# Strassen's seven products for the w_down product of a decoder layer's MLP

## The diff under test

In groups 0 to 2 of each pass the w_down product is done in two halves of two column blocks each (`j` and `j + 2`), and each half as seven products (phases m2, m5, m3, m1, m6, m4, m7) of quarters: 512 tokens by 1024 features by 512 columns, 32 matmuls into four banks. Group 3 stays. VectorE adds each product to one or two quarters of `acc`, two banks at a time. Sums of the hidden features are made by VectorE, into the places of the x sums of the pairs or in place; the x sums are saved to DRAM once a pass and loaded back for the next group by SyncE's queue. Of the five weight sums of a half VectorE makes one (`bdiff1`), GpSimd four (`bsums`), each in four pieces of 128x1024. The buffers `tmpr`, `ksT`, `lsum` and `rel_t` are laid out in two tiles that also hold the weight sums, and semaphores are shared among events of one engine. Core of the diff:

```diff
-    o.append(("wsum", 0, 3))
+    o += [("rsave",), ("wsum", 0, 3)]
...
-        if s < 3 or p == 0:
+        if s < 3:
+            o.append(("alate", s))
+            for j in range(2):
+                o += [("bdiff1", s, j), ("phase", s, j, "m2")] + ([("aboth", s)] if j == 0 else []) + [("phase", s, j, "m5"), ("phase", s, j, "m3")]
+                o += ([("adiff2", s)] if j == 0 else []) + [("phase", s, j, "m1")] + ([("adiff1", s)] if j == 0 else [])
+                o += [("phase", s, j, "m6"), ("phase", s, j, "m4")]
+                if j == 1:
+                    o.append(("wsum", s + 1, 0))
+                o.append(("phase", s, j, "m7"))
+        elif p == 0:
...
+        a_row1, a_both, a_row2 = r_both, r_low, r_high
+
+        def btile(p, s, j, i, k):
+
+            return slot(("wdn", p, s, j + 2 * k, i), 512)
+
+        b_spare = spare[:, :].rearrange("p (k n) -> p k n", n=512)
+        b_misc = misc[:, 0:4096].rearrange("p (k n) -> p k n", n=512)
+
+        goes_to = {"m2": [(1, 0, 1, None), (1, 1, -1, None)], "m5": [(0, 1, 1, None), (0, 0, -1, None)],
+                   "m3": [(0, 1, 1, "m5"), (1, 1, 1, "m2")], "m1": [(0, 0, 1, "m5"), (1, 1, 1, "m3")], "m6": [(1, 1, 1, "m1")],
+                   "m4": [(0, 0, 1, "m1"), (1, 0, 1, "m2")], "m7": [(0, 0, 1, "m4")]}
...
+                    ring += [("wdn", p, s, *qf) for j in range(2) for qf in ((j, 0), (j + 2, 1), (j + 2, 0), (j, 1))]
...
+            def phase(p, s, j, m):
+
+                uses[0] += -uses[0] % 4
+                last = len(goes_to[m]) - 1
+                banks = [bank((m, p, s, j, t), ("zsum", p, s, j, m, t // 2, last)) for t in range(4)]
+                if m == "m2":
+                    h.wait_ge(*ring_at(("wdn", p, s, j, 0)))
+                    if j == 0:
+                        h.wait_ge(*at("a_row2_early", p, s))
+                elif m == "m5":
+                    h.wait_ge(*ring_at(("wdn", p, s, j + 2, 1)))
+                    if j == 0:
+                        h.wait_ge(*at("a_row1", p, s))
+                elif m == "m3":
+                    h.wait_ge(*at("b_diff1", p, s, j))
+                elif m == "m1":
+                    h.wait_ge(*at("b_both", p, s, j))
+                    if j == 0:
+                        h.wait_ge(*at("a_both", p, s))
+                elif m == "m6":
+                    h.wait_ge(*at("b_row1", p, s, j))
+                    if j == 0:
+                        h.wait_ge(*at("a_diff2", p, s))
+                elif m == "m4":
+                    h.wait_ge(*at("b_diff2", p, s, j))
+                else:
+                    h.wait_ge(*at("b_row2", p, s, j))
+                    if j == 0:
+                        h.wait_ge(*at("a_diff1", p, s))
+                left = {"m1": a_both, "m2": a_row2, "m3": hquarter(p, 0, 0), "m4": hquarter(p, 1, 1), "m5": a_row1,
+                        "m6": hquarter(p, 1, 0), "m7": hquarter(p, 0, 1)}[m]
+                right = {"m1": b_misc, "m2": btile(p, s, j, 0, 0), "m3": b_spare, "m4": b_spare, "m5": btile(p, s, j, 1, 1),
+                         "m6": btile(p, s, j, 0, 1), "m7": btile(p, s, j, 1, 0)}[m]
+
+                def mm(t, kc):
+                    return h.matmul(banks[t][:, :], lhsT=left[:, kc, t * 128:(t + 1) * 128], rhs=right[:, kc, :], start=kc == 0, stop=kc == 7)
+
+                split = m == "m2" and j == 0
+                if split:
+                    for kc in range(6):
+                        for t in range(4):
+                            mm(t, kc)
+                    h.wait_ge(*at("a_row2", p, s))
+                for t in range(4):
+                    for kc in range(6 if split else 0, 8):
+                        ins = mm(t, kc)
+                    full(ins, m, p, s, j, t)
...
+                if u == 7 and s < 3:
+                    if s == 0:
+                        h.wait_ge(*at("rsaved_high", p))
+                    h.wait_ge(*at("hid21a", p, s, 6))
+                    done(tt(a_row2[:, 0:6, :], hquarter(p, 1, 0)[:, 0:6, :], hquarter(p, 1, 1)[:, 0:6, :], ALU.add), "a_row2_early", p, s)
...
+                elif s < 3:
+                    if s == 0:
+                        h.wait_ge(*at("rsaved_both", p))
+                    done(tt(a_row1[:, 0:6, :], hquarter(p, 0, 0)[:, 0:6, :], hquarter(p, 0, 1)[:, 0:6, :], ALU.add), "a_row1_early", p, s)
...
+                    if s < 3:
+                        h.wait_ge(*at("hid", p, s, 7, 0))
+                        done(tt(a_row2[:, 6:8, :], hquarter(p, 1, 0)[:, 6:8, :], hquarter(p, 1, 1)[:, 6:8, :], ALU.add), "a_row2", p, s)
...
+            def alate(p, s):
+                h.wait_ge(*at("hid", p, s, 7, 1))
+                h.wait_ge(*at("hid21", p, s))
+                done(tt(a_row1[:, 6:8, :], hquarter(p, 0, 0)[:, 6:8, :], hquarter(p, 0, 1)[:, 6:8, :], ALU.add), "a_row1", p, s)
+
+            def aboth(p, s):
+                if s == 0:
+                    h.wait_ge(*at("rsaved_low", p))
+                done(tt(a_both, hquarter(p, 0, 0), hquarter(p, 1, 1), ALU.add), "a_both", p, s)
+
+            def adiff2(p, s):
+                h.wait_ge(*at("a_row2", p, s))
+                done(tt(hquarter(p, 1, 0), hquarter(p, 1, 0), hquarter(p, 0, 0), ALU.subtract), "a_diff2", p, s)
+
+            def adiff1(p, s):
+                h.wait_ge(*at("a_row1", p, s))
+                done(tt(hquarter(p, 0, 1), hquarter(p, 0, 1), hquarter(p, 1, 1), ALU.subtract), "a_diff1", p, s)
+
+            def bdiff1(p, s, j):
+                h.wait_ge(*ring_at(("wdn", p, s, j + 2, 0)))
+                h.wait_ge(*ring_at(("wdn", p, s, j + 2, 1)))
+                if j:
+                    h.wait_ge(*at("ps", "m4", p, s, 0, 3))
+                done(tt(b_spare, btile(p, s, j, 0, 1), btile(p, s, j, 1, 1), ALU.subtract), "b_diff1", p, s, j)
+
+            def phase(p, s, j, m):
+                for i in range(2):
+                    h.wait_ge(*at("ps", m, p, s, j, 2 * i + 1))
+                    b0 = place[m, p, s, j, 2 * i]
+                    for n, (half, k, sign, before) in enumerate(goes_to[m]):
+                        z = acc_all[:, 4 * half + 2 * i:4 * half + 2 * i + 2, (j + 2 * k) * 512:(j + 2 * k + 1) * 512]
+                        if before:
+                            h.wait_ge(*at("zsum", p, s, j, before, i, [g[:2] for g in goes_to[before]].index((half, k))))
+                        elif s:
+                            h.wait_ge(*at("zsum", p, s - 1, 1, "m7", 1, 0))
+                        else:
+                            h.wait_ge(*at("x1b", p, 7))
+                        op = ALU.add if sign > 0 else ALU.subtract
+                        if s == 0 and before is None:
+                            ins = stt(z, z, ALPHA, psum[:, b0:b0 + 2, :], ALU.mult, op)
+                        else:
+                            ins = tt(z, z, psum[:, b0:b0 + 2, :], op)
+                        done(ins, "zsum", p, s, j, m, i, n)
...
+                before = ring[i - 4] if i >= 4 and part in (None, 0) else None
+                if before and before[0] == "wdn" and before[2] < 3:
+                    p, s, q, fh = before[1:]
+                    j = q % 2
+                    if (q // 2, fh) == (0, 0):
+                        h.wait_ge(*at("ps", "m2", p, s, j, 3))
+                        h.wait_ge(*at("b_diff2", p, s, j))
+                    elif (q // 2, fh) == (1, 1):
+                        h.wait_ge(*at("ps", "m5", p, s, j, 3))
+                        h.wait_ge(*at("b_row2", p, s, j))
+                    else:
+                        h.wait_ge(*at("ps", "m6" if fh == 0 else "m7", p, s, j, 3))
+                elif before:
+                    h.wait_ge(*at("ps", *last_use[before]))
...
+            def add(out, in0, in1, op):
+                for i in range(4):
+                    k = slice(2 * i, 2 * i + 2)
+                    ins = h.tensor_tensor(out[:, k, :], in0[:, k, :], in1[:, k, :], op)
+                return ins
+
+            def bsums(p, s, j):
+
+                b11, b12, b21, b22 = [btile(p, s, j, i, k) for i in range(2) for k in range(2)]
+                h.wait_ge(*ring_at(("wdn", p, s, j, 0)))
+                h.wait_ge(*ring_at(("wdn", p, s, j + 2, 1)))
+                if j:
+                    h.wait_ge(*at("ps", "m1", p, s, 0, 3))
+                else:
+                    h.wait_ge(*at("hid", p, s, 7, 0))
+                    h.wait_ge(*at("hid21", p, s))
+                done(add(b_misc, b11, b22, ALU.add), "b_both", p, s, j)
+                h.wait_ge(*ring_at(("wdn", p, s, j + 2, 0)))
+                h.wait_ge(*at("b_diff1", p, s, j))
+                done(add(b12, b12, b11, ALU.add), "b_row1", p, s, j)
+                h.wait_ge(*ring_at(("wdn", p, s, j, 1)))
+                h.wait_ge(*at("ps", "m3", p, s, j, 3))
+                done(add(b_spare, b21, b11, ALU.subtract), "b_diff2", p, s, j)
+                yield
+                h.wait_ge(*at("b_diff2", p, s, j))
+                done(add(b21, b21, b22, ALU.add), "b_row2", p, s, j)
...
```

(123 more changed lines are left out.)

1 line of the change is left out of this document (added).

## The program it belongs to

```python
        x = layer_norm(ALPHA * x + mix, ln1_g[l], ln1_b[l])
        # squared-ReLU MLP
        hdn = jnp.square(jax.nn.relu(jnp.einsum('bsd,df->bsf', x, w_up[l])))
        ff = jnp.einsum('bsf,fd->bsd', hdn, w_down[l])
        x = layer_norm(ALPHA * x + ff, ln2_g[l], ln2_b[l])
```

## The kernel as it stood

| what | value |
|---|---|
| time, median (lowest to highest) | 2724.49 us (2724.17 to 2745.21) |
| profiled execution: time, span of the slowest core | 2721.33 us, 2719.7 us |
| spans of the cores | 2693.5 to 2719.7 us |
| TensorE matmul busy | 2634.9 us (97%) |
| VectorE busy | 1349.9 us (50%) |
| ScalarE busy | 828.7 us (30%) |
| GpSimd busy | 126.0 us (5%), all of it DMA issues |
| granted TensorE clock | 0.991 of full speed on the slowest core |

### Profiler output for the unedited kernel

How to read it: one execution, slowest core, us unless ns; L and a number is a source line. 1 busy time by engine, 2 the same in 40 slices (tenths; PEclk the granted TensorE clock), 3 DMA queues, 4 the chain that set the end, 5 groups by cost and what they waited for, 6 DMA issues and landing times.

```text
span 2719.7 us, 39114 instructions; the slowest of 8 cores (2693.5 to 2719.7 us)
## 1 busy us (share of the span) xinstructions
PE 2634.9 (97%) x13936; PEld 1304.1 (48%) x13936; DVE 1349.9 (50%) x1983; ACT 828.7 (30%) x1633; POOL 126.0 (5%) x228
## 2 busy tenths in 40 slices
PE   6999998999999999999998999999999999999988
PEld 3446674444444444444443676344444444444433
DVE  3643544666326326326457444566624624624648
ACT  3334545333105204204203554423402501501500
POOL 2100000000000000000100000000000000000000
PEclk9999999999999999999999999999999999999999
DMA  9773446534345435435678444643434434434552
GB/s 146 116 127 67 80 81 140 148 62 86 70 72 99 78 63 108 76 64 101 130 129 175 83 84 99 140 138 53 88 63 93 82 74 85 87 74 81 94 124 109
DMA packets 82444, 263.01 MB, mean 97 GB/s; under 512 B 34000, under 2 KB 53072, under 8 KB 53968
## 3 DMA queue, kind: packets, MB, share of 16 engines
q0 software_dynamic: 46464, 211.34, 44.3%
q1 hardware_dynamic: 35792, 49.17, 5.9%
HBM read 448.21 MB, written 16.78 MB: 171 GB/s over the span
## 4 chain that ended last, share of the span: by engine, by line
PE 90%; DMA 3%; DVE 3%; ACT 2%; issue 2%; POOL 0%; DVEq 0%; ACTq 0%; POOLq 0%; SPq 0%
PE ps L665 31%; PE ps L380 27%; PE ps L626 26%; PE ps L445 2%; DMA xreg<-w_down 1%; ACT racc L696 1%; DMA y<-racc 1%; DMA rexu<-w_gate 1%; DVE racc L952 1%; PE ps L611 1%; PE ps L571 0%; DMA xreg<-rexu 0%; DVE rext L949 0%; PE ps L401 0%; PE ps L584 0%
## 5 line engine op out<-in xcount | busy, mean ns | idle before, releaser
L665 PE MATMUL ps<-wring,xreg 128*128 128x512 bf16 x3840 | 832.7, 379 | 2.1 <-ACT xreg L696 2.1
L665 PEld LDWEIGHTS ps<-wring,xreg 128*128 128x128 bf16 x3840 | 375.1, 98 | 457.0 <-issue 5.8
L380 PE MATMUL ps<-xreg,wring 128*128 128x512 bf16 x1792 | 403.7, 383 | 15.6 <-ACT racc L696 11.4
L949 DVE TENSOR_TENSOR racc<-racc,ps 128x512 f32<-128x512 f32 x240 | 164.7, 686 | 488.5 <-PE ps L665 430.4
L380 PE MATMUL ps<-wring,xreg 128*128 128x256 bf16 (+1 forms) x2592 | 350.4, 294 | 1.9 <-DVE rexu L952 1.9
L380 PEld LDWEIGHTS ps<-wring,xreg 128*128 128x128 bf16 x2592 | 250.4, 98 | 93.2 <-issue 15.0
L380 PEld LDWEIGHTS ps<-xreg,wring 128*128 128x128 bf16 x1792 | 174.2, 99 | 224.5 <-issue 30.5
L900 ACT COPY tmpr<-ps 128x512 f32<-128x512 f32 x58 | 34.0, 586 | 675.9 <-PE ps L626 668.8
L626 PE MATMUL ps<-xreg,lsum 128*128 128x512 bf16 x928 | 219.2, 379 | 0.0
L626 PE MATMUL ps<-xreg,wring 128*128 128x512 bf16 x928 | 209.8, 379 | 0.0
L952 DVE SCALAR_TENSOR_TENSOR racc<-racc,ps 128x512 f32<-128x512 f32 x128 | 87.7, 685 | 216.0 <-PE ps L665 170.2
(11 more groups left out here) (141 smaller groups left out, 2268.4 us busy)
## 6 DMA issues: line engine op xcount, KB each, us to landing
wring<-w_up POOLq DMA_DIRECT2D x64, 1024.0 KB, 9.0
wring<-w_down POOLq DMA_DIRECT2D x60, 1024.0 KB, 8.8
wring<-w_gla POOLq DMA_DIRECT2D x26, 1024.0 KB, 9.2
racc<-x_own SPq DMA_DIRECT2D x16, 1024.0 KB, 14.9
y<-racc SPq DMA_DIRECT2D x15, 1024.0 KB, 4.5
xreg<-xT_prev POOLq DMA_DIRECT2D x16, 512.0 KB, 23.3
xreg<-xT_own POOLq DMA_DIRECT2D x16, 512.0 KB, 20.9
wring<-w_qs POOLq DMA_DIRECT2D x8, 1024.0 KB, 9.9
```

Source lines behind the costliest of these rows:

```text
L380: ins = h.matmul(out, lhsT=lhs(kc), rhs=rhs(kc), start=kc == 0, stop=kc == 15)
L665: ins = h.matmul(bk[:, :], lhsT=hid(p)[:, fc, t * 128:(t + 1) * 128], rhs=w[fc // 8][:, fc % 8, :], start=fc == 0, stop=fc == 15)
L949: return h.tensor_tensor(out, in0, in1, op)
```

## On the chip

The edit saved 0.92% of the run time.

The kernel takes 2700.74 us (2695.26 to 2704.23) against 2724.35 us (the medians of four executions each): 0.9908 of before, 95% interval 0.988 to 0.9936. That is 23.6 us of the 82.9 us that the matmuls left out are worth; 59 us went somewhere else. Comparisons here use undisturbed executions; the last experiment had too few of them for an interval and is read from its profiled execution.

The account below looks back on a forecast made before the run. TensorE was taken to bound the w_down groups; saving 82.9 us gives 2641.6 us if all new work hides, and 24 us for GpSimd's price and the SBUF exclusion gives 2666 us, range 2638 to 2735 us.

Parts of the forecast that it names:

- 64 of 512 matmuls a group: w_down groups on TensorE: seven products of eight save 13.8 us a group, 82.9 us in six groups.
- 2641.6 us forecast for all new work hidden: Whole kernel: the time if all the work added in the w_down groups hides behind TensorE's products.
- VectorE's adds from PSUM, 1.24 us each, fit: Each half group: 24 adds, 29.8 us, plus four first-half sums of 2.28 us, take 39 of 48 us.
- In time for the banks: VectorE in a half group: its 39 of 48 us of work was claimed to be done in time for the banks.
- GpSimd has 2.34 us a piece free: GpSimd's 16 dependent pieces a half: about 2.34 us each available; each 0.1 us beyond costs 19 us in all.
- The estimate from the Trainium skill: GpSimd's piece price from 4497 ns for an add of 2048 fp32: 2.25 us, which would end at 2642 us.
- 24 us for both doubts: Allowance counted for GpSimd's unknown piece price and the SBUF exclusion together, giving 2666 us.
- GpSimd's price: Cost of a GpSimd piece, given by no row; in the strongest slower case 3.1 us, for 2788 us.
- an even chance of the exclusion: First half: VectorE's and GpSimd's sums shutting each other out of SBUF adds up to 9.1 us; an even chance.
- some 5 us a group: First half of each group: the exclusion's excess beyond the slack, 30 us in all.

Follow-up runs that it names:

- the last experiment: Against the changed kernel: first-half adds from PSUM replace seven-eighths of VectorE's four SBUF sums, and second-half m2 banks are emptied before b_diff1; 2659.5 and 2681.0 us.

## Looking back

### Why the prediction was only half right

The kernel was forecast at 2666 us, faster by 58 us; it came out at 2700.7 us, 23.6 us faster, inside the range of 2638 to 2735 us but at less than half of the gain.

- *64 of 512 matmuls a group, 82.9 us in all.* Right. With GpSimd's sums cut to a quarter the kernel took 0.9713 of before, about 2646 us, under 5 us above the 2641.6 us forecast for all new work hidden.
- *VectorE's adds from PSUM, 1.24 us each, fit.* The price was right (1.20 to 1.22 us), and with GpSimd's sums cut to a quarter they fit. "In time for the banks" did not hold in the kernel as changed, since it took VectorE's sums at the 2.28 us that they cost alone: beside GpSimd's they took 3.5 to 4.2 us in the first half, and m1 waited 1.34 us for its banks; with GpSimd's sums quartered that wait was gone. On the slowest core m1's waits come to 7.2 us.
- *GpSimd has 2.34 us a piece free.* Its pieces cost 2.09 us alone, so by itself it would have been in time. (The estimate from the Trainium skill, GPSIMD Engine Reference, section 3, was 2.25 us, from an fp32 figure; the bf16 piece is a little quicker.) VectorE's and GpSimd's SBUF sums do shut each other out: with VectorE's four sums of the first half cut to an eighth and replaced by adds from PSUM, VectorE as busy as before, GpSimd's four sums took 34.4 us instead of 41.1 us and m7's wait of 2.67 us went. The Trainium skill (SBUF — State Buffer, Who interferes with whom) states this for a VectorE instruction with two SBUF inputs against a GpSimd instruction that reads SBUF, and not for one with a single SBUF input; the trace agrees on both, 3.5 to 4.2 us against 2.28 us, and 1.2 us for the adds from PSUM with GpSimd at work.
- *24 us for both doubts: GpSimd's price, and an even chance of the exclusion, at some 5 us a group.* This is the step that failed: the loss measured 59 us. For the first half 5 us a group was the right size; in the third group the second half began 53.4 us in, 5.1 us behind seven products of 6.91 us. That it came out so near is in part luck: the slack in that figure needs GpSimd's price, which no row had; GpSimd began 4.2 us into the group and not 3, and its sums were stretched by 7.7 us and not by 9.1. What the sum put at nothing is the second half, as if it began afresh. Behind GpSimd's last sum of the first half stand two weight loads; the second landed 12.4 to 16.9 us after its issue, VectorE stood 3.6 to 9.5 us before b_diff1, which in two groups of six was then held up by GpSimd's next sum as well, and m2's full banks stood behind b_diff1 in VectorE's order. So the second half's m3 waited 1.0 to 5.4 us, 20.7 us in all on the slowest core. Emptying m2 first, nothing else changed, took the kernel from 0.9908 to 0.9821 of before, about 24 us.
- *The clock was not in the sum.* After the stops TensorE's granted clock was at 0.50 for some microseconds; seven products of the slowest core took 13.9 us more for it.

Main cause: GpSimd's weight sums, stretched by VectorE's sums from SBUF, with what was ordered behind them, gave back most of the gain. Cutting each to a quarter brought 0.9908 to 0.9713 of before, about 53 us of the 59 us lost. About 24 us came back by VectorE's order alone, with the late loads left as they were; the rest is m7's wait (16.0 us on the slowest core), the waits of m1 (7.2 us) and m6 (3.4 us) for VectorE's stretched sums, and the lower clock after m7 (4.7 us). On that core the trace adds up: 82.9 us less 48.1 us of waits less 13.9 us of lower clock leaves 20.9 us, and the six groups got shorter by 20.1 us (645.3 us against 6 x 110.9 us). Its whole span got shorter by 17.2 us (2719.7 to 2702.5 us); the 2.9 us between lie outside the groups, and their cause stays open.

### What to carry to other kernels

When work moves to an idle engine, follow what stands behind it in its own queue and in every queue that waits for it, into the next stage: here a sum 2.7 us late cost 2.7 us where it was used, and up to twice that again through the loads and the bank emptying behind it. Put the freeing of a scarce buffer ahead of work that waits for a transfer; that one reordering was worth about as much as the whole change had brought. And count sums of two SBUF operands on VectorE and GpSimd as sharing time, unless a trace shows otherwise.

### What the runs showed that was not expected

In the first half VectorE's SBUF sum got in after the GpSimd piece that was running (b_diff1, asked for at 1113.35 in a piece that ended at 1115.4, was done at 1117.56). In the second half it did not always: in two of the six groups b_diff1 took 6.8 and 7.0 us. And with VectorE's sums of the first half replaced by adds from PSUM, b_diff1 began at 1158.57 in the second of four pieces, the other two ran first at 2.1 us each, and it was done at 1166.55; the six groups of that kernel show 6.8 to 8.6 us for a sum of 2.28 us. So cutting a sum in four did not always let VectorE in between. What decides the turn stays open; it was not tried.

A stop of 2.7 us was enough for the clock to fall in some groups and not in others: with m2 emptied first, m7 took 8.75 us in four groups of six after the same wait, and 7.07 us in two.
